# Weight panels placed over dead attention tiles, unread TensorE products between the last expert picks, and the last norm's squares on VectorE

**Profiler page.** The page is one execution under the profiler, slowest core; times in us unless marked ns, Lnnn a source line. Parts: engine busy times, 40 slices in busy tenths (PEclk is TensorE's granted clock), DMA queues, the critical chain, the costliest instruction groups (busy, mean ns, idle before and its releaser), DMA issues.

```text
span 463.3 us, 7735 instructions; the slowest of 8 cores (454.4 to 463.3 us)
## 1 busy us (share of the span) xinstructions
PE 323.6 (70%) x3184; PEld 196.1 (42%) x3184; DVE 217.5 (47%) x603; ACT 128.3 (28%) x297; POOL 88.5 (19%) x91
## 2 busy tenths in 40 slices
PE   3999999999999999695016675765433574337463
PEld 3999956753564465363002262322100151005133
DVE  1954171010801552144066629796567745554551
ACT  4824051131331322124002201413001443013353
POOL 2500000000000000000412324354334234233200
PEclk9989899998989988999557778667555566555757
DMA  7999332069997698927999999999999999999930
GB/s 201 326 336 324 144 91 91 1 209 319 331 267 257 203 311 276 308 105 245 335 319 320 351 344 306 348 318 337 328 340 344 343 339 335 325 345 319 360 132 13
DMA packets 18292, 125.64 MB, mean 271 GB/s; under 512 B 3336, under 2 KB 4732, under 8 KB 6464
## 3 DMA queue, kind: packets, MB, share of 16 engines
q0 software_dynamic: 9792, 71.31, 45.0%
q1 hardware_dynamic: 8464, 53.83, 35.9%
HBM read 124.49 MB, written 0.88 MB: 271 GB/s over the span
## 4 chain that ended last, share of the span: by engine, by line
PE 49%; DMA 33%; issue 6%; DVE 6%; ACT 2%; POOL 1%; SPq 0%; DVEq 0%; ACTq 0%; POOLq 0%
DMA expert_rows<-in_uv,idx 27%; PE banks L675 10%; PE banks L156 9%; PE banks L532 6%; PE banks L1007 4%; PE banks L508 3%; PE banks L968 3%; DMA ring<-in_out 2%; DMA expert_rows<-in_uv,idxS 2%; PE banks L501 2%; DVE expert_rows L1685 2%; PE banks L882 2%; PE banks L644 2%; PE banks L591 2%; PE banks L593 2%
## 5 line engine op out<-in xcount | busy, mean ns | idle before, releaser
L1007 PE MATMUL banks<-expert_rows,diag 128*32 128x256 f32 x544 | 64.4, 562 | 117.6 <-DVE diag L1621 117.6
L1685 DVE SCALAR_TENSOR_TENSOR expert_rows<-expert_rows,hf_rep 128x1024 f32<-128x1024 f32 x68 | 83.3, 1225 | 81.1 <-DMA expert_rows<-in_uv,idx 76.3
L491 POOL DMA_INDIRECT expert_rows<-in_uv,idx x64 | 73.6, 1150 | 158.6 <-PE banks L1007 129.0
L1007 PEld LDWEIGHTS banks<-expert_rows,diag 128*32 128x32 f32 x544 | 14.7, 132 | 155.4 <-DVE diag L1621 127.0
L1269 ACT ACTIVATE act<-pre 128x1 f32<-128x1 f32 x68 | 13.6, 202 | 142.2 <-DVE expert_rows L1685 142.1
L675 PE MATMUL banks<-ring,hfT 128*32 128x256 f32 x288 | 25.2, 424 | 0.0
L675 PE MATMUL banks<-ring,h_tail 128*32 128x256 f32 x384 | 25.1, 415 | 0.0
L1621 DVE TENSOR_SCALAR diag<-const,act,g 128x32 f32<-128x32 f32 x64 | 19.0, 296 | 2.8 <-ACT act L1269 2.8
L968 PE MATMUL banks<-ring,hpT 128*32 128x128 f32 x384 | 17.5, 351 | 0.4 <-issue 0.4
L675 PEld LDWEIGHTS banks<-ring,h_tail 128*32 128x32 f32 x384 | 13.7, 117 | 8.9 <-issue 1.6
L968 PEld LDWEIGHTS banks<-ring,hpT 128*32 128x32 f32 x384 | 15.4, 147 | 3.3 <-issue 2.1
(11 more groups left out here) (284 smaller groups left out, 574.6 us busy)
## 6 DMA issues: line engine op xcount, KB each, us to landing
ring<-in_gate SPq DMA_DIRECT2D x4, 2048.0 KB, 16.4
ring<-in_query SPq DMA_DIRECT2D x3, 2048.0 KB, 10.6
ring<-in_ple SPq DMA_DIRECT2D x2, 2048.0 KB, 21.0
ring<-in_bk SPq DMA_DIRECT2D x4, 512.0 KB, 14.8
ring<-in_up SPq DMA_DIRECT2D x1, 2048.0 KB, 22.5
ring<-in_bv SPq DMA_DIRECT2D x1, 2048.0 KB, 18.9
ring<-in_bq SPq DMA_DIRECT2D x1, 2048.0 KB, 24.6
ring<-in_mla_cache SPq DMA_DIRECT2D x1, 2048.0 KB, 9.9
```

The costliest lines, as they stand in the source:

```text
L491: nc.gpsimd.indirect_dma_start(buf[:, i % BUFS, :], None, d["uv"], bass.IndirectOffsetOnAxis(which, 0)).then_inc(S(f"expert_in{i % BUFS}") ...
L1007: last = nc.tensor.matmul(ps[QUAD * a:QUAD * (a + 1), SUM_BANK[s], 0:QCOLS], diag[:, i % 4, :], buf[:, i % BUFS, D + QCOLS * a:D + QCOLS * ...
L1685: nc.vector.scalar_tensor_tensor(row, row, 1.0, rep[s][:, :], ALU.mult, ALU.mult, accum_out=pre[:, i % 4:i % 4 + 1]).then_inc(S("dotted"), 1)
```

**Old kernel.**

| what | value |
|---|---|
| median of 3 runs | 463.11 us (462.71 to 464.36) |
| the profiled execution | 465.05 us |
| its span on the slowest core (core 5) | 463.3 us |
| spans of the eight cores | 454.4 to 463.3 us |
| PE, DVE, ACT, POOL busy | 323.6, 217.5, 128.3, 88.5 us |
| DMA | 125.64 MB, mean 271 GB/s |

**Reference program.**

```python
h = rmsnorm(x, g_mix)
c_q, c_kv, k_r, q_b, k_b, v_b, gate_a, gate_b = split(h @ w_in)
o_a = mla_attend(...)            # 8 heads over 256 latent columns, 32 rotary
o_b = band_attend(...)           # 8 heads of 64, bias by clipped distance
x = x + (sigmoid(gate_a) * (o_a @ w_a_proj) + sigmoid(gate_b) * (o_b @ w_b_proj)) @ w_out
x = x + peer_ffn(rmsnorm(x, g_ffn))
x = x + sigmoid(rmsnorm(x, g_ple) @ w_ple_gate) * (p @ w_ple_proj)
y = rmsnorm(x, g_final)

def peer_ffn(h):                 # per frame: 8 heads, 16 experts each, out of 16384
    q = (h @ w_query).reshape(.., 8, 2, 128)
    s = einsum('nhpd,hpkd->nhpk', q, sub_keys)       # scores against 2 x 128 keys
    idx, g = two_stage_top_16(s)                     # g is softmaxed
    a = gelu(einsum('nd,nhkd->nhk', h, expert_u[idx]))
    return einsum('nhk,nhkd->nd', g * a, expert_v[idx])
```

**Change tried.** Seven things are done, in one diff:

- The MLA tiles `cT`, `cTs`, `kr4`, `krT` and `krS` and those beside them now lie in one stretch whose place is used again by the new tile `query0` and, later, by gather buffers. `gate` moves behind `w_high`.
- SP loads `query2` where it loaded `query0`, and loads `query0` later, between `band_cache` and `a_proj`, behind waits for the MLA scores, their maxima and seven output stores.
- The ring loses `query2`; `query3` takes slot 0 (after `gate2`), `ple1` slot 3 (after `b_proj`), `ple0` slot 2 (after `out0`).
- Set S's first query product stands ahead of pick 0 and the second beside pick 2; the parts of unit 0 are spread anew around them.
- POOL waits for the third query product ahead of gather 2.
- After each of the picks 63 to 66 TensorE does one product of 512 columns into a bank that nobody reads.
- In set B's finish VectorE does the squares of the last norm, and ScalarE fetches the root's table ahead of the first squares.

```diff
 PANELS = [...
-          ("b_proj", 3), ("out0", 2), ("out1", 4), ("ple1", 0), ("query1", 1), ("query2", 3), ("query3", 2),
-          ("ple0", 4)]
+          ("b_proj", 3), ("out0", 2), ("out1", 4), ("query1", 1), ("query3", 0), ("ple1", 3),
+          ("ple0", 2)]
...
-    query(1, SET_S, 0)
-    query(5, SET_S, 1)
+    query(2, SET_S, 1)
...
-    steps += routed(0, 3) + [("rows", SET_B)] + routed(3, 7) + [("hfT", SET_B)] + queried(SET_B) + routed(7, 9) + [("rows", SET_S)]
-    steps += [("score", 1)] + routed(9, 13) + [("hfT", SET_S), ("score_copy", 1)] + routed(13, ROUTE_PARTS)
+    steps += routed(0, 3) + [("rows", SET_B)] + routed(3, 6) + [("hfT", SET_B)] + queried(SET_B) + routed(6, 8) + [("rows", SET_S)]
+    steps += [("score", 1)] + routed(8, 11) + [("hfT", SET_S), ("query", SET_S, 0), ("score_copy", 1)] + routed(11, ROUTE_PARTS)
+    steps += [("query_copy", SET_S, 0), ("turn", SET_S, 0), ("turn_copy", SET_S, 0)]
...
-            gate = sb(c, "gate", [P, 2, 3, QCOLS])
-            sb(c, "gate_rest", [P, 1760 - 6 * QCOLS])
+            query0 = sb(c, "query0", [P, KD, 512])
+            sb(c, "query0_rest", [P, 960])
...
-                sp.dma_start(query0[:, :, :].rearrange("p k n -> p (k n)"), d["query0"]).then_inc(S("query0_in"), 16)
+                sp.dma_start(query2[:, :, :].rearrange("p k n -> p (k n)"), d["query2"]).then_inc(S("query2_in"), 16)
...
-                for name in ("uv_bias", "band_cache", "a_proj"):
+                for name in ("uv_bias", "band_cache"):
                     load_panel(name)
+                sp.wait_ge(S("scored"), PAIRS + 1)
+                sp.wait_ge(S("mla_peaked"), PAIRS + 1)
+                sp.wait_ge(S("own_out"), 16 * 7)
+                sp.dma_start(query0[:, :, :].rearrange("p k n -> p (k n)"), d["query0"]).then_inc(S("query0_in"), 16)
+                load_panel("a_proj")
...
-                for name in ("query2", "query3", "ple1", "ple0"):
+                for name in ("query3", "ple1", "ple0"):
...
+                    if i == 2:
+                        pool.wait_ge(S("query_out"), 3)
...
                     last.then_inc(S("expert_used"), 1)
                     i += 1
+                    if len(items) - 4 <= i < len(items):
+
+                        nc.tensor.matmul(ps[:, 1, :], const[:, C_IDENT:C_IDENT + P], spread[:, :, :].rearrange("p a m -> p (a m)"),
+                                         start=True, stop=True)
...
                 def finish(s, j):
                     n, tail = FINISHED.index(s), s == FINISHED[-1]
+                    if tail and j == 1:
+                        fetch_table(ACT.Sqrt, 2)
...
-                        if j == 8:
+                        if j == 8 and not tail:
...
-                    if tail and j in (1, 6):
+                    if tail and j == 6:
                         fetch_table(ACT.Sqrt, 2)
...
                             tensor_tensor(x[:, s, cols], x[:, s, cols], pgate[:, cols], ALU.add).then_inc(S("ple_added"), 1)
+                            if s == FINISHED[-1]:
+                                dve.wait_ge(S("ple_added"), 2 * n + b + 1)
+                                nc.vector.scalar_tensor_tensor(pgate[:, cols], x[:, s, cols], 1.0, x[:, s, cols], ALU.mult, ALU.mult,
+                                                               accum_out=small[:, 62 + b:63 + b]).then_inc(S("fin_squared"), 1)
```

More of the change, by code:

```diff
@@ L209, in layer @@
             rcol = sb(c, "rcol", [P, 8])
[L210 to L215, removed]
-            with ExitStack() as first:
+            with ExitStack() as first:
+                cT = sb(first, "cT", [P, NC, SEQ])
+                cTs = sb(first, "cTs", [P, NC, SAMP])
+                kr4 = sb(first, "kr4", [P, TT, P])
+                krT = sb(first, "krT", [P, SEQ])
+                krS = sb(first, "krS", [P, MLAK])
                 mask = sb(first, "mask", [P, SEQ])
@@ L245, in layer @@
             w_high = sb(c, "w_high", [P, KD, 512], F32R)
+            gate = sb(c, "gate", [P, 2, 3, QCOLS])
         diag_r = qlP[:, :, :, :].rearrange("p f h t -> p (f h t)")
@@ L250, in layer @@
         with ExitStack() as c:
-            query0 = sb(c, "query0", [P, KD, 512])
+            query2 = sb(c, "query2", [P, KD, 512])
             keys = sb(c, "keys", [P, 2 * HEADS, NK])
@@ L888, in query_of @@
                     if g:
-                        await_panel("query2")
+                        pe.wait_ge(S("query2_in"), 16)
                         await_panel("query3")
@@ L893, in query_of @@
                         await_panel("query1")
-                    w = [query0 if 2 * g + i == 0 else panel(f"query{2 * g + i}", KD, 512) for i in range(2)]
+                    w = [(query0, query2)[g], panel(f"query{2 * g + 1}", KD, 512)]
                     pe.wait_ge(S("hfT_in"), s + 1)
```

**Estimate beforehand.** Bound: DMA engines, full at 335 GB/s during expert gathers, plus a short serial tail. Gather stage -7.0, unread products -1.6, squares -0.95 sum to -9.5 us: 455.5 against the profiled 465.05, carried over to 453.6; range 449.0 to 459.5.

**Effect.** Change in run time: -1.6%.

| | median us | lowest to highest | runs |
|---|---|---|---|
| before | 463.14 | 462.71 to 464.36 | 4 |
| the change | 456.26 | 454.89 to 466.30 | 4 |

The ratio is 0.9838, with a 95% interval of 0.9806 to 0.9869: faster by 6.9 us, where 9.5 were forecast. The median lies in the range of 449.0 to 459.5. The profiled execution of the change is the one of 454.89 us; its slowest core spans 453.1. In some executions the cores of one die show a lower granted clock and take longer: of the change the run of 466.30 us, which the ratio leaves out, and of before the profiled one, in which cores 4 to 7 took about 5 us longer. Core 5, from which all rows ahead of the prediction are, is one of these.

A forecast was written before the change was run, and what follows sets the result against it.

The forecast's parts named there:

- First dot after the issue: Start of the gathers: first dot 7.8 us after first issue instead of 15.6, with no panels in the way; bounds 4.3, 12.2.
- `a_proj` one us late: Panel queue near 148 us: behind `query0`, `a_proj` lands 1.3 later, delaying PE and all behind it by 1.0 us.
- Two operations behind the reciprocal, +1.5: VectorE before the first index: two operations on 512 columns now follow the reciprocal, adding 1.5 us to the path to `idx`.
- A faster pace of the first six picks, -1.7: Gather stage: the first six intervals between dots fall from 3.39 us each to 3.114, without panels beside them; -1.7 us.
- The hole at 200 to 211 would be full: DMA engines ahead of the gathers: `query3` and `ple1` fill the idle stretch; the last panel is over at about 219.
- Unread products, -1.6: Tail: the product after pick 66 costs 0.44; full clock saves 1.8 on gate products and 0.2 on turns and norm sums.
- Squares, -0.95: Last norm: VectorE squares 128 columns itself, so PE's norm sum starts at 457.3 instead of 458.26; -0.95 us.
- the early table, 0: ScalarE in the tail: fetching a table ahead of the first squares is covered by PE's gate products; gain 0.
- The slow tail: Rival, chance 0.29: the clock does not rise in the tail, +0.9 instead of -1.6; 456.0 us.
- The late `a_proj`: Rival, chance 0.14: `a_proj` late by all of `query0`, 6.3 us; 458.9 with the fast tail, 461.4 without.
- The faster start: Rival, chance 0.09: `a_proj` just in time and first dot 4.3 us after the issue; 449.1 us.
- The stores: Rival, chance 0.05: `query0` waits for seven output stores, holding `a_proj`; PE waits 13.2 us, 468.2 with the slow tail.

The follow-up runs named there:

- the last pair: Changed kernel with parts 11 and 12 back and no unread product between picks 66 and 67: 464.02 us, ratio 0.9937; same with `query0` behind `a_proj`: 465.11, no ratio.

**Why the prediction came out as it did.**

The direction, the size of the largest term and the fast tail were right, and the median fell into the range, 2.7 us above the forecast. Not all of its steps held, and that it came so near is in part luck, as the count below shows.

**First dot after the issue: held.** 15.3 fell to 6.6 on chip 1 and 14.4 to 6.7 on chip 2; 7.8 was taken. No bound was broken: 4.3 was the lower one. An estimate from the Trainium skill ("DMA: Bandwidth & Descriptors", Anatomy of one DMA) makes it 4.4 us; from issue to dot the eight cores now have 6.6 in the mean. No panel is in the way there, but the next gathers are issued meanwhile, so this is not one transfer alone.

**`a_proj` one us late: mis-sized, and from one core.** The mis-sized term is the 1.3 us by which the panel was to land later. On chip 2, where PE comes to those products at the same time in both kernels, it lands 2.9 later; on chip 1, against PE's arrival, 2.8 in the mean of cores 0 to 3. The spare time was not the trouble: the 0.6 us of core 5 were the least of all eight cores, the others had 0.9 to 3.1. But the 1.3 rest on the hole from 148 to 153 of core 5, where PE was late (162.03, on cores 0 to 3 155.6 to 156.4). On cores 0 to 3 the DMA share was 0.78 to 1.00 in that stretch, and low (0.08 to 0.40) only from 144 to 146. Core 0 of the kernel before:

```profile
144.00:146.00 2.00, 2.00 (x22) 0.60 (x13) 0.42 (x1) 0.34 (x1) 0.00 (x0) 1.00 0.15 66
...
148.00:153.00 5.00, 5.00 (x26) 1.48 (x26) 1.07 (x2) 2.67 (x5) 0.14 (x1) 1.00 0.99 288
```

That the smaller hole makes the whole difference is argued and not shown. In the changed profile seven of eight cores wait, 1.0 to 3.2 us, and 1.5 in the mean of cores 0 to 3. The other 1.6 of the +3.1 are no wait: 1.1 of them are there at 60 us already, where nothing had been moved yet, and chip 2 doesn't show them. I put them down to the two executions, which is argued and not shown either. That `query0` is what makes `a_proj` late is shown by the last pair: with the order turned round, the waits of 1.9 to 5.5 us are gone.

**Two operations behind the reciprocal, +1.5: held.** On every core of chips 1 and 2 the first issue comes 2.07 us after the reciprocal's start before, and 3.59 in the change: 1.52. That only 0.5 of it stand in the first table is because cores 0 to 3 of chip 1 were 1.0 us faster from `a_proj` to the reciprocal; why, stays open, and on chip 2 the stretch is +1.8.

**A faster pace of the first six picks, -1.7: wrong.** This is the step that failed. I put the 3.39 us of each of the first six intervals down to panels beside them. The trace of before already spoke against it. The 21.0 us of the earlier trace rows are the median of two panels; they took 16.9 and 25.1, so the last landed at 235.8 and not near 231. The first dot is at 234.33, so nearly all that the panels delay is in the time from issue to first dot, which the sum already took back. Measured, the first six intervals are 3.24 before and 3.25 after in the mean of the cores of chip 2 (chip 1: 3.28 and 3.23), so they are longer than the later ones with and without panels; the cause stays open. The whole stage got no shorter on either chip (+0.4, +0.8).

**The hole at 200 to 211 would be full: wrong**, without a price in the sum. It moved to 214 to 220. The prediction had the last panel over at 219; on core 5 it is over near 214, and the gathers wait for their indices.

**Unread products, -1.6: the mechanism held, two sizes were off and nearly cancelled.** -2.1 was measured net. The cost of the one in series was taken as 0.44 from "eleven products"; the rows of the profile count instructions, and each of these float32 products is two. The trace of before showed it: two picks have eight products, and their row reads x16. Two of them at 0.44 are 0.89; measured are 1.13, and 1.06 from its start to the next pick's. The gain was larger than taken, since the gate products of the eight cores without unread products took 5.0 to 6.6 us and not only the 5.44 of core 5. In the prediction the rule that activity releases the throttle ("TensorE: Matmul & The Clock Gate", Part 1, of the Trainium skill) stood for this case, and the trace agrees: the granted clock of the last stretch went from 0.50 to 0.99, and on chip 3 the gate products take 3.70 us on 15 of 16 cores with unread products, and 4.98 to 6.58 without.

**Squares, -0.95, and the early table, 0: held** (1.05, 0). The table load is again followed after 1.29 us by the next operation.

**Rivals.** The slow tail (0.29) is ruled out: 3.70 us for the gate products on every core of the changed kernel on chip 1. It was not far off: from 436 to 438, up to the third unread product, the granted clock was still 0.50. The late `a_proj` (0.14) happened in part on chips 1 and 4, by waits of 1.0 to 5.8 us of its 6.3. The faster start (0.09) did not come: 6.6 from issue to dot, not 4.3. The stores held nothing: `a_proj` is issued at 146.5 on core 5, ahead of its 151.3 of before.

**The count.** By the first table the sum was 2.4 us too good: 2.1 at `a_proj`, of which the wait explains 0.5, and 2.1 for the pace and 0.1 for the tail, less 1.0 and 0.9 of the two stretches up to the first dot. So misses of 4.3 us were cancelled in part by 1.9 that came better than forecast, and that is luck.

**What to carry to other kernels.**

Before a transfer is put ahead of another, read the hole that it is to fill, and the spare time of the one behind it, on all cores. Here one core's hole gave 1.3 us of delay, and some 3 were measured. Once no panels stand in the way of a gather, the next bound is the chain that makes its first index, and each operation put on that chain then costs its full time. A product issued only for the clock should lie in a wait: three did, and paid; the fourth stood in series and gave 0.6 us of it back.

**What the runs showed of the hardware.**

- **A granted clock between the two levels.** On chip 2 the granted clock reads 0.81 over whole stretches (140 to 150 and 200 to 211 us, above), and on four of the eight cores of the changed kernel in the tail too. There the 128 gate products took 4.41 us, on the others 3.70. Core 0, timeline and windows:

```profile
445.68 4.41 PE L976 MATMUL banks<-ring,hpT 128*32 128x128 f32 x128
```

```profile
446.00:448.00 2.00, 2.00 (x72) 2.00 (x64) 0.16 (x1) 1.54 (x3) 0.00 (x0) 0.81 0.00 0
```

  What sets it wasn't tried.
- **Full clock makes waits.** The same kernel waits for `a_proj` at clock 1.00 and not at 0.81 (chips 1 and 2), and the same shows within one execution on chip 4: six cores at 1.00 waited 2.2 to 5.8 us, two at 0.81 did not. A measurement at the lower clock hides such a loss.
- **A float32 product of 128 x 128 by 512 columns** is two instructions in the profile: 2.08 us at a granted clock of 0.50 (at 430.79 on core 5 of the changed kernel), and 1.13 at 1.00.
- **The pace of the gathers** from the seventh on is 3.13 to 3.15 us for 1 MB a core, as the mean over eight cores that all work, in all fourteen profiles on four chips.
